# Hymba-style mLSTM/GLA layer with a hierarchical MoE: scratch laid out by token tile, padded query built on GpSimd, one semaphore per load

## The edit

The scratch tensors `qk`, `kR`, `qG`, `rows` and `nM` get the token tile as their first dimension and the partition next, so that one tile's data of one partition lie together: 4 KB for `qk`, 5 KB for `kR`, 2 KB for `qG` where they were pieces of 512 bytes. Each store of a 128x512 result is split into four columns of 128 tokens. The values are stored with the column of ones of the denominator already between the heads, and loaded in one piece (`VW` is 4 * 129 + 512). The GLA query is loaded once, unpadded, and GpSimd multiplies it by two 0/1 columns into the padded buffer. Every load has its own semaphore, and each engine waits for what it reads: TensorE for `qk` first, for `row` and `kr` before their transposes, for `q2` before the products kr x q2, for `val` before the products with the values.

```diff
@@ project_tokens
-        val = sb("val", [P, D])
+        val = sb("val", [P, VW])
+                pool.memset(val[:, 0:H * DA].rearrange("p (h d) -> p h d", d=DA)[:, :, DV:DA], 1.0).then_inc(ones_made, 1)
-                    act.activation(val[:, 0:W], ps_u[2][:, :], ACT.Copy).then_inc(val_ready, 1)
+                    act.activation(val[:, 0:H * DA].rearrange("p (h d) -> p h d", d=DA)[:, :, 0:DV],
+                                   ps_u[2][:, :].rearrange("p (h d) -> p h d", d=DV), ACT.Copy).then_inc(val_ready, 1)
@@ project_channels
-                        sp.dma_start(dst, res[i % 2][:, :]).then_inc(res_out[i % 2], 16)
+                        sp.dma_start(dst.rearrange("c p t -> p c t"), chunks(res[i % 2][:, :])).then_inc(res_out[i % 2], 16)
-                            store(NV * pair + v, S["kR"][pair, v, :, tok])
+                            store(NV * pair + v, S["kR"][tiles, :, pair, v, :])
...
@@ recur
-                    pool.wait_ge(loaded[u], 16 * NL * i + 16 * NL)
+                    pool.wait_ge(qs_in[u], 16 * i + 16)
+                    pool.wait_ge(nM_in[u], 16 * i + 16)
                     pool.wait_ge(pm_ready, t)
                     pool.tensor_tensor(arg[:, :, :], nM[u][:, :, :], ...).then_inc(arg_ready, 1)
+                    for h in range(2):
+                        pool.tensor_scalar(q2[u][:, :, :, h, :], qs[u][:, :, :, :], own[:, h:h + 1], None, ALU.mult).then_inc(q2_ready, 1)
...
-                    load(qk[u][:, :, :], S["qk"][:, :, tok].rearrange("m p t -> p m t"))
-                    load(rowT[u][:, :], S["rows"][:, :, tok].rearrange("q h t -> (q h) t"))
-                    load(nM[u][:, :, :], S["nM"][:, tok].rearrange("(o h) t -> o h t", o=1).to_broadcast((P, H, P)))
-                    load(kr[u][:, :, :, :], S["kR"][:, :, :, tok].rearrange("q v p t -> p q v t"))
-                    for h in range(2):
-                        r = slice(h * DK, (h + 1) * DK)
-                        load(q2[u][r, :, :, h, :], S["qG"][:, :, r, tok].rearrange("q v p t -> p q v t"))
-                    load(va[u][:, :, 0:DV], S["val"][row, :, 0:W].rearrange("o p (h d) -> (o p) h d", h=H))
-                    load(vg[u][:, :, :], S["val"][row, :, W:D].rearrange("o p (h d) -> (o p) h d", h=H))
+                    sp.dma_start(qk[u][:, :, :], S["qk"][row].rearrange("o p m t -> (o p) m t")).then_inc(qk_in[u], 16)
+                    sp.dma_start(rowT[u][:, :], S["rows"][row].rearrange("o q h t -> (o q h) t")).then_inc(row_in[u], 16)
+                    sp.dma_start(nM[u][:, :, :], S["nM"][row].to_broadcast((P, H, P))).then_inc(nM_in[u], 16)
+                    sp.dma_start(qs[u][:, :, :, :], S["qG"][row].rearrange("o p q v t -> (o p) q v t")).then_inc(qs_in[u], 16)
+                    sp.dma_start(kr[u][:, :, :, :], S["kR"][row].rearrange("o p q v t -> (o p) q v t")).then_inc(kr_in[u], 16)
+                    sp.dma_start(val[u][:, :], S["val"][row].rearrange("o p d -> (o p) d")).then_inc(val_in[u], 16)
...
-                    pe.wait_ge(loaded[u], 16 * NL * i + 16 * NL)
+                    pe.wait_ge(qk_in[u], 16 * i + 16)
...
+                    pe.wait_ge(row_in[u], 16 * i + 16)
+                    pe.wait_ge(kr_in[u], 16 * i + 16)
...
+                    pe.wait_ge(q2_ready, 2 * t + 2)
...
+                    pe.wait_ge(val_in[u], 16 * i + 16)
@@ program
-        "val": scratch("s_val", (NT, P, D)),
-        "qk": scratch("s_qk", (8, P, T)),
-        "kR": scratch("s_kR", (2, 5, P, T)),
-        "qG": scratch("s_qG", (2, 2, P, T)),
+        "val": scratch("s_val", (NT, P, VW)),
+        "qk": scratch("s_qk", (NT, P, 8, P)),
+        "kR": scratch("s_kR", (NT, P, 2, 5, P)),
+        "qG": scratch("s_qG", (NT, P, 2, 2, P)),
...
-        "rows": scratch("s_rows", (4, H, T)),
-        "nM": scratch("s_nM", (H, T)),
+        "rows": scratch("s_rows", (NT, 4, H, P)),
+        "nM": scratch("s_nM", (NT, H, P)),
```

More of the change, by code:

```diff
@@ L57 @@
 LN_CAP = 2.0 ** 60
+DA = DV + 1
+VW = H * DA + W
 C_I, C_F, C_R, C_QKG, C_QK = 0, 32, 64, 80, 80 + 512
@@ L157, in project_tokens @@
         xg_ready, zero_made, zeroed = sem("ta_xg"), sem("ta_zero"), sem("ta_zeroed")
+        ones_made = sem("ta_ones")
         xT_out, gate_out, val_out = sem("ta_xT_out"), sem("ta_gate_out"), sem("ta_val_out")
@@ L215, in step @@
                     sp.dma_start(S["val"][row].rearrange("o p d -> (o p) d"), val[:, :]).then_inc(val_out, 16)
+                sp.wait_ge(ones_made, 1)
                 over_tiles(sp, step)
@@ L270, in step @@
                     act.wait_ge(unit, 4 * t + 3)
-                    act.activation(val[:, 0:W], ps_u[2][:, :], ACT.Copy).then_inc(val_ready, 1)
+                    act.activation(val[:, 0:H * DA].rearrange("p (h d) -> p h d", d=DA)[:, :, 0:DV],
+                                   ps_u[2][:, :].rearrange("p (h d) -> p h d", d=DV), ACT.Copy).then_inc(val_ready, 1)
                     act.wait_ge(unit, 4 * t + 4)
-                    act.activation(val[:, W:D], ps_u[3][:, :], ACT.Copy).then_inc(val_ready, 1)
+                    act.activation(val[:, H * DA:VW], ps_u[3][:, :], ACT.Copy).then_inc(val_ready, 1)
                 over_tiles(act, step)
@@ L506, in group @@
                     following = g + 1 if isinstance(g, int) else sp.snap(g + 1)
-                    tok = bass.ds(g * GRP, GRP)
+                    tiles = bass.ds(g * CPG, CPG)
                     def store(i, dst):
                         sp.wait_ge(res_ready, NRES * g + i + 1)
-                        sp.dma_start(dst, res[i % 2][:, :]).then_inc(res_out[i % 2], 16)
+                        sp.dma_start(dst.rearrange("c p t -> p c t"), chunks(res[i % 2][:, :])).then_inc(res_out[i % 2], 16)
                     for pair in range(2):
                         for v in range(5):
-                            store(NV * pair + v, S["kR"][pair, v, :, tok])
+                            store(NV * pair + v, S["kR"][tiles, :, pair, v, :])
                             if pair == 0 and v == 0:
@@ L518, in group @@
                                 for q, ap in enumerate((UR, E1, E2, FG)):
-                                    sp.dma_start(S["rows"][q, :, tok], ap[:, :]).then_inc(rows_out, 16)
-                                sp.dma_start(S["nM"][:, tok], NM[:, :]).then_inc(rows_out, 16)
+                                    sp.dma_start(S["rows"][tiles, q].rearrange("c h t -> h c t"), chunks(ap[:, :])).then_inc(rows_out, 16)
+                                sp.dma_start(S["nM"][tiles].rearrange("c h t -> h c t"), chunks(NM[:, :])).then_inc(rows_out, 16)
                                 sp.dma_start(S["dec"][:, bass.ds(g * CPG, CPG)], dec[:, :]).then_inc(rows_out, 16)
@@ L524, in group @@
                         for v in range(2):
-                            store(NV * pair + 5 + v, S["qG"][pair, v, :, tok])
+                            store(NV * pair + 5 + v, S["qG"][tiles, :, pair, v, :])
                     for m in range(NCONV):
-                        store(2 * NV + m, S["qk"][m, :, tok])
+                        store(2 * NV + m, S["qk"][tiles, :, m, :])
                         opening = isinstance(g, int) and g == 0
@@ L833, in recur @@
 def recur(nc, sem, K, S, w_out, w_stage):
-    DA = DV + 1
     with ExitStack() as ctx:
@@ L845, in recur @@
         kr = [sb(f"r_kr{i}", [P, 2, 5, P]) for i in range(2)]
+        qs = [sb(f"r_qs{i}", [P, 2, 2, P]) for i in range(2)]
         q2 = [sb(f"r_q2{i}", [P, 2, 2, 2, P]) for i in range(2)]
-        va = [sb(f"r_va{i}", [P, H, DA]) for i in range(2)]
-        vg = [sb(f"r_vg{i}", [P, H, P]) for i in range(2)]
+        own = sb("r_own", [P, 2])
+        val = [sb(f"r_val{i}", [P, VW]) for i in range(2)]
+        va = [v[:, 0:H * DA].rearrange("p (h d) -> p h d", d=DA) for v in val]
+        vg = [v[:, H * DA:VW].rearrange("p (h d) -> p h d", d=P) for v in val]
         gate = [sb(f"r_gate{i}", [P, D]) for i in range(2)]
@@ L893, in recur @@
         fixed, made, w_in_sem = sem("rc_fixed"), sem("rc_made"), sem("rc_w")
-        loaded = [sem("rc_loaded0"), sem("rc_loaded1")]
+        qk_in = [sem("rc_qk0"), sem("rc_qk1")]
+        row_in = [sem("rc_row0"), sem("rc_row1")]
+        nM_in = [sem("rc_nM0"), sem("rc_nM1")]
+        qs_in = [sem("rc_qs0"), sem("rc_qs1")]
+        kr_in = [sem("rc_kr0"), sem("rc_kr1")]
+        val_in = [sem("rc_val0"), sem("rc_val1")]
         gate_in = [sem("rc_gate0"), sem("rc_gate1")]
-        NL = 8
+        q2_ready = sem("rc_q2")
         scored, turned, a_done = sem("rc_scored"), sem("rc_turned"), sem("rc_a_done")
@@ L915, in _ @@
                 pool.memset(G[:, :, :], 0.0).then_inc(made, 1)
-                for u in range(2):
-                    pool.memset(q2[u][:, :, :, :, :], 0.0).then_inc(made, 1)
-                    pool.memset(va[u][:, :, DV:DA], 1.0).then_inc(made, 1)
+                pool.affine_select(out=own[:, 0:1], in_=K["one"][:, :], compare_op=ALU.is_ge, fill=0.0,
```

(30 more changed lines are left out.)

## What the kernel has to compute

```python
def parallel_mixer(xn, w_in, ...):
    p = xn @ w_in
    q_m, k_m, v_m, o_m, i_m, f_m, q_g, k_g, v_g, z_g, r_g = split_proj(p)
    qk = silu(causal_dwconv(concat([q_m, k_m]), conv_w, conv_b))
    ...
    h_m = mlstm_chunked(q_m, k_m * 128 ** -0.5, v_m, ig, lf)    # 4 heads of 128, chunks of 128
    la = log_sigmoid(r_g @ w_gla_gate + b_gla_gate) / 16
    h_g = gla_chunked(q_g * 64 ** -0.5, k_g, v_g, la)           # 4 heads, keys of 64, values of 128
    hc = concat([head_rmsnorm(h_m), head_rmsnorm(h_g)])
    return (hc * head_norm * concat([sigmoid(o_m), silu(z_g)])) @ w_out

h = x + parallel_mixer(rmsnorm(x), ...)
h = h + hier_moe(rmsnorm(h), ...)
out = rmsnorm(h)
```

## Baseline

| what | value |
|---|---|
| device time, median of 3 runs (lowest to highest) | 2313.03 us (2304.4 to 2314.01) |
| span of the profiled execution | 2311.3 us |
| projections by channel, stretch 440 to 762 us: TensorE / VectorE / ScalarE busy | 291.07 / 220.65 / 178.50 us of 322.00 |
| the same stretch: granted TensorE clock, DMA share, GB/s | 0.97, 0.29, 99 |
| recurrence, stretch 902 to 1020 us: TensorE / VectorE / ScalarE / GpSimd busy | 83.26 / 64.69 / 41.86 / 9.83 us of 118.00 |
| the same stretch: granted TensorE clock, DMA share, GB/s | 0.79, 0.80, 211 |
| recurrence: first load issued, first and last score product | 761.2, 778.8 and 1020.6 us |
| landing time of one load, median: `r_qk`, `r_kr`, `r_nM`, `r_q` (each of two), `r_va`, `r_vg`, `r_gate` | 6.4, 11.6, 10.3, 9.7, 6.4, 6.7, 6.9 us |
| landing time of one store of `res` (256 KB), median | 2.4 us |

### Its profile

How to read it: one execution, slowest core, us unless ns; L and a number is a source line. 1 busy time by engine, 2 the same in 40 slices (tenths; PEclk the granted TensorE clock), 3 DMA queues, 4 the chain that set the end, 5 groups by cost and what they waited for, 6 DMA issues and landing times. The chain is left out here.

```text
span 2311.3 us, 33486 instructions
## 1 busy us (share of the span) xinstructions
PE 1954.6 (85%) x10314; PEld 1651.5 (71%) x10315; DVE 1269.0 (55%) x2064; ACT 1027.9 (44%) x1882; POOL 196.9 (9%) x203
## 2 busy tenths in 40 slices
PE   5999998689999476767999589999999999999800
PEld 4888887467777376766888468788888888888700
DVE  5232231475777355554333578856546866665677
ACT  5333332455565233333222167755545756564500
POOL 0000000100000000000000011111010111111143
PEclk9999999799999678778999689999999999999955
DMA  6344432532332678774444269977565986777587
GB/s 209 109 155 153 163 145 104 132 128 79 96 113 87 153 200 218 195 223 140 145 145 178 104 247 370 356 295 284 202 263 209 370 346 230 296 299 272 203 280 270
DMA packets 224181, 471.98 MB, mean 204 GB/s; under 512 B 30000, under 2 KB 108096, under 8 KB 224144
## 3 DMA queue, kind: packets, MB, share of 16 engines
q1 hardware_dynamic: 195744, 367.20, 46.5%
q0 software_dynamic: 17312, 63.97, 7.9%
q10 hardware_dynamic: 11088, 40.38, 4.3%
HBM read 349.14 MB, written 122.34 MB: 204 GB/s over the span
## 5 line engine op out<-in xcount | busy, mean ns | idle before, releaser
L1858 DVE TENSOR_TENSOR we_lo<-w_stage,we_hi 128x1024 fp32r<-128x1024 f32 (+1 forms) x416 | 451.0, 1137 | 47.1 <-ACT we_hi L1793 41.8
L1793 ACT ACTIVATE we_hi<-w_stage 128x1024 fp32r<-128x1024 f32 (+1 forms) x416 | 377.8, 992 | 49.4 <-DMA w_stage<-in_w_gu_dram 49.3
L65 PE MATMUL ps_u<-wt_hi,xT_hi 128*128 128x512 f32 x512 | 202.7, 396 | 9.2 <-DVE wt_lo L311 9.2
L65 PE MATMUL pe_u<-we_hi,xe_hi 128*128 128x256 f32 x720 | 203.2, 282 | 3.5 <-DVE we_lo L1858 3.5
L65 PE MATMUL pc_u<-xc_hi,wc_hi 128*128 128x512 f32 (+1 forms) x416 | 168.6, 405 | 42.2 <-DVE wc_lo L713 37.5
L67 PE MATMUL ps_u<-wt_hi,xT_lo 128*128 128x512 f32 x512 | 201.0, 393 | 0.0
L66 PE MATMUL ps_u<-wt_lo,xT_hi 128*128 128x512 f32 x512 | 200.8, 392 | 0.0
L66 PE MATMUL pe_u<-we_lo,xe_hi 128*128 128x256 f32 x720 | 199.7, 277 | 0.0
L67 PE MATMUL pe_u<-we_hi,xe_lo 128*128 128x256 f32 x720 | 199.7, 277 | 0.0
L67 PE MATMUL pc_u<-xc_hi,wc_lo 128*128 128x512 f32 (+1 forms) x416 | 165.7, 398 | 0.0
L66 PE MATMUL pc_u<-xc_lo,wc_hi 128*128 128x512 f32 (+1 forms) x416 | 165.2, 397 | 0.0
(11 more groups left out here) (289 smaller groups left out, 3824.7 us busy)
## 6 DMA issues: line engine op xcount, KB each, us to landing
w_stage<-in_w_gu_dram SPq DMA_DIRECT2D x256, 512.0 KB, 9.0
w_stage<-in_w_down_dram SPq DMA_DIRECT2D x128, 512.0 KB, 11.7
s_ys<-ysb ACTq DMA_DIRECT2D x45, 512.0 KB, 8.1
s_ys<-zero_y POOLq DMA_DIRECT2D x16, 1024.0 KB, 5.3
s_kR<-res SPq DMA_DIRECT2D x40, 256.0 KB, 2.4
r_kr<-s_kR SPq DMA_DIRECT2D x16, 640.0 KB, 11.6
x_in<-in_x_dram SPq DMA_DIRECT2D x16, 512.0 KB, 3.8
wt_stage<-in_w_in_dram SPq DMA_DIRECT2D x32, 256.0 KB, 4.4
```

Of the source, the lines that this page charges most:

```text
L65: pe.matmul(out, ah, bh, start=first, stop=False)
L1793: act.activation(w_hi[:, k, c], w_stage[:, k, c], ACT.Copy).then_inc(w_hid, 1)
L1858: dve.tensor_tensor(w_lo[:, k, c], w_stage[:, k, c], w_hi[:, k, c].bitcast(F32), ALU.subtract).then_inc(w_split, 1)
```

## Expected

The prediction took DMA transfers in 512-byte pieces to set the recurrence's pace. Its sum was 2313 - 73 (periods) - 8 (stage start) + 7 (projection stores) = 2239 us, stated as 2240 us, range 2222 to 2268.

## On the chip

Run time went down by 2.9%.

The changed kernel takes 2242.83 us (median; 2240.16 to 2246.3) against 2313.52 us before: a ratio of 0.9709, 95% interval 0.9686 to 0.9732. It is faster by about 71 us. The span of its profiled execution is 2244.4 us.

A forecast was written before the change was run, and what follows sets the result against it.

The forecast's parts named there:

- The transfers bound the recurrence at 16.1 us a tile, and larger pieces make computing the bound: Recurrence over 16 tiles: roughly 6 us of each period is transfer; larger pieces cut transfer to 8.7 us, below 10.1 computing.
- A period of 11.2 us, 73 us saved over 15 periods: Recurrence: each tile's period falls from 16.1 to 11.2 us, 15 x 4.9 = 73 us saved.
- 1.3 us forecast: Recurrence: each of GpSimd's two added products costs about its present 128x512 operation, 1.3 us, mostly during the tile before.
- the tile that it was taken from: Recurrence before the change: one tile computing from 875.33 to 885.41, 10.1 us, with the next starting at 890.65.
- 8 us at the start of the stage: Start of the recurrence: 17.6 us from first issue to first product was to shrink by about 8 us.
- 7 us lost to the smaller stores of the channel projections: Channel projections: 88 stores in 512-byte pieces, each about 0.5 us longer; up to 15 us, half hidden, 7 us lost.
- the two rates that it used: Channel projection stores of 256 KB: priced at 200 GB/s for small pieces against 370 GB/s.
- The rival for a slower end: Projections and recurrence: 88 stores each hold VectorE 1 us more, late GpSimd products keep period 15.5 us; about 2385 us; slower 0.03.

## Looking back

### Why the prediction was nearly right in the total, and where it was not

The main cause of the 71 us is the new layout of the recurrence's inputs, which are loaded in pieces of 2 to 5 KB where they were mostly pieces of 512 bytes. The layout alone, without own semaphores and without work on GpSimd, took 2224.8 us against 2309.5 us before (0.9645, interval 0.9624 to 0.9667). The semaphores alone, with the old layout, took 2301.9 us against 2311.7 us (0.9959, interval 0.9947 to 0.9972). The change as made, at 2242.8 us (0.9709, interval 0.9686 to 0.9732), gains less than its layout does. Within the layout the size of the pieces was not tried apart from the joined load of the values and the order of the loads; what speaks for the size is that one load of the same 640 KB, that of the keys `kr`, landed after 6.9 us where it took 11.6 us.

The steps one by one, with the traces of before and after:

- *The transfers bound the recurrence at 16.1 us a tile, and larger pieces make computing the bound.* Right. The period fell from 16.0 to 11.95 us and no wait of TensorE in the steady tiles ends with a transfer, where such waits took 61.0 us before. At equal DMA share the engines move 345 instead of 255 GB/s. The 16.1 us is a slip: tile starts at 778.8 and 1018.9 us make 16.0 us, 1.5 us less over 15 periods. The forecast had no term for TensorE's clock, though it was at 0.79 in these tiles before and 0.93 after; of the 56.9 us saved in 14 periods, 19.15 us are TensorE's shorter busy time. What the clock alone is worth was not tried.
- *A period of 11.2 us, 73 us saved over 15 periods.* This is the failed step: the term was mis-sized. The traces give 56.9 us over 14 periods and 3.1 us at the last tile, 60.0 us. Two things were missing. First, GpSimd's work was priced by its own length (1.3 us forecast, 1.6 us measured for each query product) and held to be hidden. But waiting for its loads shifted GpSimd's addition into VectorE's gated products (the ones that multiply the results by norm and gate): these took 2.58 us instead of 1.14 us for four, and a tile 11.48 us. With the addition moved behind the query products the kernel took 2227.2 us and a period 10.4 us. Second, three of the 14 tiles ran partly at the lower level of TensorE's clock and took 14.5, 14.5 and 16.1 us. Against 11.2 us a tile these three alone are 11.6 us too long; the other eleven, 10.2 to 11.6 us each, come out 1.1 us short of the forecast together. So the 11.2 us had room for the collision (the tile that it was taken from computes for 10.1 us, and no reason was given for the 1.1 us on top), and what exceeded it lies in the three tiles with the lower clock. Against the 145.8 us that the same 14 periods take with the addition moved, the changed kernel loses 10.0 us in idle and 11.5 us in busy time of TensorE.
- *8 us at the start of the stage.* 9.7 us by the start of the second tile (794.7 to 785.0 us). The first product starts 13.7 us earlier, but the first tile then waits 1.6 us for its keys and 2.1 us for its query.
- *7 us lost to the smaller stores of the channel projections.* Measured: none. The stage ends at the same time within 0.2 us, VectorE's waits for these stores are 30.9 us where they were 31.1 us, and a store lands after 2.3 us. The price was taken from loads of small pieces and put on stores; by the two rates that it used it would also be 0.6 us a store and not 0.5 us.
- *The rival for a slower end,* stores that hold VectorE up and late GpSimd products that keep the period at 15.5 us: neither came. GpSimd did lengthen the period, but by holding VectorE and not by being late.

The later stages took 2.7 us longer than before in these two traces, for which no cause was found. The sum of the traces is -60.0 - 9.7 + 2.7 = -67.0 us, the difference of the spans 66.9 us. The forecast 2240 us was within 3 us of the 2243 us measured partly by luck: the saving taken too large by 13 us and the loss that did not come, 7 us, mostly cancel, and the start's saving came out 1.7 us larger. The medians, 70.7 us apart, are also further apart than these two traces.

The stall of VectorE beside the addition is what the Trainium skill describes (SBUF — State Buffer, "Who interferes with whom"): VectorE's second input comes through a read port that it shares with GpSimd, and one blocks while the other holds it. The trace agrees for GpSimd's tensor-by-tensor addition. It agrees only in part for GpSimd's product of a tensor with a column, which reads SBUF too: during its 1.6 to 1.85 us one of VectorE's products took 0.69 to 0.77 us, the others beside it kept their 0.34 us, so neither engine held the other for the whole instruction. The measurement decides.

Left open: why the clock fell in three tiles of the changed kernel. From the second tile to the last it did in none of the three variants with periods of 10.4 to 10.9 us, of which one has the collision in nearly every tile (the query loaded by DMA, 2231.7 us); it fell in seven tiles of the changed kernel with one joint wait for all loads (2253.9 us). How the work on GpSimd's side and the separate waits share the 18 us between the change and its layout alone was tried in four combinations. Building the query on GpSimd costs 11 us with separate waits (2242.8 against 2231.7 us) and 29 us with a joint wait (2253.9 against 2224.8 us). With the query loaded by DMA, separate and joint waits, 2231.7 and 2224.8 us, have intervals that overlap. Beside these runs the kernel before took 2309.5 to 2313.5 us, so a few microseconds between two variants settle nothing.

### What to carry to other kernels

Where a stage waits for loads while the DMA engines are busy but move little, make the pieces larger before splitting semaphores: while the transfers set the pace, splitting them gained 10 us here and the layout 85 us. A finer wait changes *when* another engine works, and so what it collides with; look for instructions that grew longer in the trace after, not only for waits. Price a helper on GpSimd by what it does to VectorE at the moment at which its data arrive.

### What was not expected of the hardware

- A 128x512 addition of two tensors on GpSimd (1.3 to 1.4 us) lengthened one of VectorE's 128x128 products of two SBUF operands beside it from 0.34 to 1.36 us. A 128x512 product of a tensor and a column on GpSimd (1.6 us) lengthened one to 0.69 to 0.77 us, and left the others beside it at 0.34 us.
- Stores of 256 KB from SBUF in pieces of 512 bytes landed as fast as in pieces of 2 KB: 2.3 against 2.4 us. With most loads in pieces of 512 bytes the recurrence moved 255 GB/s per unit of share, in 2 to 5 KB pieces 345.
- With small pieces the engine that issues loads is itself held: 8.12 us for two query loads in a tile of the old layout, against 0.33 us for the one load of the changed kernel.
- In one of the changed kernel's slow tiles the clock fell from 1.00 to 0.50, the lower of its two levels (1.2 and 2.4 GHz), between 832 and 834 us. TensorE had been busy 8.43 of the 9.60 us before the tile, with a wait of 0.95 us at their end, and waited another 1.06 us in the tile. Other tiles had the same two waits and kept 1.00. The columns are stretch, its length, busy time and instructions of TensorE, weight load, VectorE, ScalarE and GpSimd, granted clock, DMA share, GB/s:

```profile
820.00:829.60 9.60, 8.43 (x68) 7.81 (x68) 8.15 (x28) 5.93 (x25) 3.48 (x3) 1.00 0.73 271
829.60:844.10 14.50, 12.63 (x75) 11.64 (x75) 11.62 (x37) 5.93 (x25) 5.65 (x4) 0.76 0.71 263
...
834.00:836.00 2.00, 2.00 (x11) 2.00 (x11) 0.90 (x3) 2.00 (x9) 0.00 (x0) 0.50 0.44 162
```
